# Scaling the second set of normed tokens from units already turned in PSUM

**Profiler page.** One profiled execution on the slowest core, in us unless ns is written; L12 is line 12 of the kernel. 1 busy time (PEld: TensorE's weight loads), 2 busy tenths in 40 slices (PEclk: granted clock), 3 DMA queues, 4 the chain that ended last, 5 costly groups with the idle time before them and its releaser, 6 DMA issues.

```text
span 1899.9 us, 26256 instructions
## 1 busy us (share of the span) xinstructions
PE 1874.5 (99%) x10688; PEld 1587.0 (84%) x10688; DVE 1337.0 (70%) x1826; ACT 1004.9 (53%) x1462; POOL 39.0 (2%) x47
## 2 busy tenths in 40 slices
PE   7999999999999999999999999999999999999998
PEld 3899888999888998988788887788888888778887
DVE  5788789888789878855755566755566555786555
ACT  3465544564544655444544456554455444666444
POOL 1300000000000000000000000000000000000000
PEclk9999999999999999999999999999999999999999
DMA  9645675535676644465567754367755776536775
GB/s 364 223 147 182 222 241 195 188 124 174 221 246 198 211 156 134 155 220 187 161 219 225 225 190 144 133 210 220 228 197 181 226 226 213 182 111 197 226 230 166
DMA packets 123319, 375.17 MB, mean 197 GB/s; under 512 B 14080, under 2 KB 32640, under 8 KB 122432
## 3 DMA queue, kind: packets, MB, share of 16 engines
q1 hardware_dynamic: 118320, 352.11, 56.0%
q0 software_dynamic: 4592, 19.90, 3.0%
q10 hardware_dynamic: 288, 1.51, 0.2%
HBM read 360.87 MB, written 10.49 MB: 195 GB/s over the span
## 4 chain that ended last, share of the span: by engine, by line
PE 92%; DVE 5%; ACT 1%; DMA 1%; issue 1%; SPq 0%; DVEq 0%; ACTq 0%
PE PS L676 28%; PE PS L678 27%; PE PS L677 27%; DVE w_lo L2110 2%; PE PS L850 1%; PE PS L869 1%; DMA raw<-weights 1%; PE PS L1258 1%; ACT w_hi L1512 1%; PE PS L1091 1%; PE PS L959 1%; PE PS L1247 1%; PE PS L940 1%; PE PS L859 0%; PE PS L813 0%
## 5 line engine op out<-in xcount | busy, mean ns | idle before, releaser
L2110 DVE TENSOR_TENSOR w_lo<-raw,w_hi 128x1024 fp32r<-128x1024 f32 x600 | 731.7, 1233 | 390.9 <-ACT w_hi L1512 389.4
L1512 ACT ACTIVATE w_hi<-raw 128x1024 fp32r<-128x1024 f32 x600 | 625.3, 1057 | 446.9 <-DMA raw<-weights 443.9
L676 PE MATMUL PS<-w_hi,h_hi 128*128 128x512 f32 (+1 forms) x1280 | 494.9, 387 | 2.1 <-DVE w_lo L2110 1.3
L678 PE MATMUL PS<-w_hi,h_lo 128*128 128x512 f32 (+1 forms) x1280 | 488.4, 382 | 0.0
L677 PE MATMUL PS<-w_lo,h_hi 128*128 128x512 f32 (+1 forms) x1280 | 488.1, 381 | 0.0
L676 PEld LDWEIGHTS PS<-w_hi,h_hi 128*128 128x128 f32 x1280 | 240.7, 188 | 54.8 <-issue 5.1
L678 PEld LDWEIGHTS PS<-w_hi,h_lo 128*128 128x128 f32 x1280 | 240.7, 188 | 47.2
L677 PEld LDWEIGHTS PS<-w_lo,h_hi 128*128 128x128 f32 x1280 | 240.9, 188 | 45.5 <-issue 1.0
L676 PE MATMUL PS<-h_hi,w_hi 128*128 128x256 f32 x896 | 258.3, 288 | 0.7 <-issue 0.3
L676 PE MATMUL PS<-w_hi,g_hi 128*128 128x512 f32 (+1 forms) x656 | 257.1, 392 | 0.1
L677 PE MATMUL PS<-h_lo,w_hi 128*128 128x256 f32 x896 | 253.4, 283 | 0.0
(11 more groups left out here) (302 smaller groups left out, 1663.8 us busy)
## 6 DMA issues: line engine op xcount, KB each, us to landing
raw<-weights SPq DMA_DIRECT2D x610, 512.0 KB, 3.9
act_mem<-arena SPq DMA_DIRECT2D x144, 64.0 KB, 3.0
arena<-act_mem SPq DMA_DIRECT2D x36, 256.0 KB, 3.6
qk<-weights POOLq DMA_DIRECT2D x12, 512.0 KB, 4.2
v<-weights POOLq DMA_DIRECT2D x12, 512.0 KB, 5.1
x<-weights SPq DMA_DIRECT2D x8, 512.0 KB, 8.0
qk<-cond_in POOLq DMA_DIRECT2D x2, 1024.0 KB, 5.1
arena<-arena SPq DMA_DIRECT2D x32, 64.0 KB, 2.6
```

The lines of the kernel that those rows point to most:

```text
L676: pe.matmul(dst, hi, m_hi_, start=first, stop=False, **kw)
L678: return pe.matmul(dst, lo, m_hi_, start=False, stop=last, **kw)
L1512: nc.scalar.activation(w_hi[:, r, :], raw[:, r, :], ACT.Copy).then_inc(w_hi_ready, 1)
L2110: V.tensor_tensor(w_lo[:, r, :], raw[:, r, :], f32(w_hi[:, r, :]), ALU.subtract).then_inc(w_lo_ready, 1)
```

**Starting point.**

| what | value |
|---|---|
| time, median of 3 runs | 1902.87 us (1902.48 to 1903.45) |
| span of the profiled execution | 1899.9 us |
| TensorE matmul busy | 1874.5 us, 99% of the span |
| VectorE busy | 1337.0 us, 70% |
| ScalarE busy | 1004.9 us, 53% |
| TensorE's part of the chain that ended last | 92% |

**Reference program.**

```python
def rmsnorm(x, g):
    xf = x.astype(jnp.float32)
    y = xf * lax.rsqrt(jnp.mean(xf * xf, axis=-1, keepdims=True) + RMS_EPS)
    return (y * g.astype(jnp.float32)).astype(x.dtype)

# end of layer 0
h = h + FFN_RESIDUAL_WEIGHT * swiglu(rmsnorm(h, ffn2_norm[0]), ...)
kv = rmsnorm(h, kv_norm) @ kv_w               # shared keys and values
...
# start of layer 1
h = h + FFN_RESIDUAL_WEIGHT * swiglu(rmsnorm(h, ffn1_norm[1]), ...)
```

**Patch.** The four calls of `turn_unit(4, ...)` in TensorE's `keys_values` are gone. VectorE reads set 4 from the banks 2 to 5 in which set 3 was turned, and reads banks 2 and 3 first, ahead of `rope(4)`. TensorE waits for those two reads before it writes the first slot of the second key block into banks 2 and 3; the wait that stood later, ahead of the values, is gone.

```diff
                 k0, k1, v0 = range(c, c + 12, BLOCK)
+                pe.wait_ge(unit_gained, UNITS * 4 + 2)
                 wide_slot(k1, 0, (2, 3), kv_hi, kv_lo)
-                turn_unit(4, 0, 6)
                 wide_slot(k1 + 1, 1, (2, 3), kv_hi, kv_lo)
                 turn_qk(4, (0, 1))
-                wide_slot(k1 + 2, 2, (2, 3), kv_hi, kv_lo)
-                turn_unit(4, 1, 7)
-                wide_slot(k1 + 3, 3, (2, 3), kv_hi, kv_lo)
-                turn_unit(4, 2, 4)
-                pe.wait_ge(unit_gained, UNITS * 4 + 2)
-                wide_slot(v0, 0, (6, 7), kv_hi, kv_lo)
-                turn_unit(4, 3, 5)
-                wide_slot(v0 + 1, 1, (6, 7), kv_hi, kv_lo)
+                wide_block(k1, (2, 3), 2, 4, kv_hi, kv_lo)
+                wide_block(v0, (6, 7), 0, 2, kv_hi, kv_lo)
                 turn_qk(5, (2, 3))
...
-                dve.wait_ge(unit_turned, UNITS * s + u + 1)
+                dve.wait_ge(unit_turned, UNITS * X_OF_SET[s] + u + 1)
...
+                gain_unit(4, 0, 2)
+                gain_unit(4, 1, 3)
                 rope(4)
                 split(k1 + AHEAD)
-                gain_unit(4, 0, 6)
                 split(k1 + 1 + AHEAD)
+                gain_unit(4, 2, 4)
                 low_unit(4, 0)
                 split(k1 + 2 + AHEAD)
-                gain_unit(4, 1, 7)
+                gain_unit(4, 3, 5)
+                low_unit(4, 1)
                 split(k1 + 3 + AHEAD)
-                low_unit(4, 1)
-                gain_unit(4, 2, 4)
+                low_unit(4, 2)
                 rope(5)
                 split(v0 + AHEAD)
-                gain_unit(4, 3, 5)
-                low_unit(4, 2)
                 split(v0 + 1 + AHEAD)
                 low_unit(4, 3)
```

**Effect.** The edit hardly moved the run time (+0.22%).

The changed kernel takes 1908.2 us (median of 10 runs, 1905.99 to 1911.54). The kernel before, run beside it on the same chips, takes 1903.73 us (1902.44 to 1908.11). The ratio is 1.0022 with a 95% interval of 1.0013 to 1.0030: slower by 0.22%, or 4.2 us (the two medians alone differ by 4.5).

What follows compares the result with a forecast made beforehand. The prediction took TensorE to bound the kernel where the change acts: a new wait of 4.3 us less 1.8 us for four removed turned units, some 2.5 us more, gives 1905.4 us, range 1904.0 to 1908.0.

Steps and rivals of the forecast that it cites:

- What the turns are worth: TensorE at the boundary: each of four removed turned units costs 0.44 us between matmuls, 1.8 us in all on the path.
- The wait: TensorE before the second key block: stands still about 4.3 us until VectorE has read banks 2 and 3 for set 4.
- Nothing of the wait is won back, nothing else waits: After the second key block's start: later slots are ready in time either way; VectorE's other moved work has slack.
- The sum is plus 4.3 less 1.8, some 2.5 us: Whole kernel: TensorE's standstill of 4.3 us less 1.8 for four removed turns gives 1905.4 us, 0.13% slower.
- the likeliest case: Whole kernel: 1905.4 us, 0.13% slower, with no clock loss counted; 64% for a time within 0.2%.
- the rival way: TensorE's clock falls to 0.50 after the new standstill, costing 2 us more: 1907.4 us; slower was given 32%.

**Why the prediction was right on the wait and left out the clock.**

The kernel became slower because TensorE, which bounds it, stands still for 4.5 us before the second key block, and its clock is then halved for some microseconds. In the profiled execution of the changed kernel the stretch from the boundary's last turned unit to the next feed-forward grew from 35.51 to 40.88 us. The wait cost 4.49 us and the matmuls behind it, most of them at half clock, took 2.75 too long; that leaves 1.87 for what the removed turns gave back (4.49 + 2.75 - 1.87 = 5.37). With VectorE's two reads moved ahead of the boundary's weight splits, and nothing else altered, the wait and the clock's fall are gone and the kernel takes 1901.34 us beside 1903.93 of the kernel before, ratio 0.9990 (0.9982 to 0.9999).

- **What the turns are worth: right.** The prediction took 0.44 us for each turned unit from the starts of the matmuls around it, 1.8 for four. The stretch is 1.94 us shorter with the turns gone and no wait, and the sum above leaves 1.87.
- **The wait: right.** It was read as 4.3 us. TensorE would arrive one slot of matmuls before the old first turn, and VectorE's two reads stand behind a split that waits for ScalarE. Measured were 4.49, 4.08 and 4.56 us in the three profiled executions that have this wait, two of the changed kernel and one with the four turns put back into it; the view of waits says 4.3, 3.9 and 4.4.
- **Nothing of the wait is won back, nothing else waits: right.** In the changed kernel no other wait of TensorE appears between 1400 and 1470 us.
- **The failed step: "The sum is plus 4.3 less 1.8, some 2.5 us".** It held the clock at 1.00 for the likeliest case, gave no reason why a standstill of 4.3 us should leave it there, and kept the fall for the rival way, at 2 us. The rival came true. Each of the three executions with the wait shows the clock at 0.50 behind it, and the matmuls there took 2.75, 1.75 and 1.76 us too long, of which 0.13 is the restart and the rest the clock. With the wait filled by 18 matmuls of no use the clock stayed at 1.00 and the stretch was 2.56 us over before: that is the sum that was forecast, and in these runs it holds only where TensorE is kept busy.
- **The time.** The forecast was 1905.4 us, 0.13% slower, with 64% for a time inside a band of 0.2% and 32% for slower; measured is 0.22% slower, 0.13% to 0.30%, so the less likely side came out, though the interval reaches over the band's edge. The ratio on the earlier median of 1902.87 us gives 1907.1, inside the range of 1904.0 to 1908.0 and next to the 1907.4 that the forecast gave for the rival way; it lies in the range because that was drawn wide enough for the clock's fall, not because the sum was right. The later median of 1908.2 lies just above it, and the kernel before had moved up too, by 0.9 us. The stretch's loss in two executions, 5.37 and 3.94 us, lies on both sides of the timed 4.2.

That the clock's price varies with no change in the program can be seen in two executions of the changed kernel. In one the clock fell while TensorE stood still, and 13 matmuls were slowed, from the first on; in the other it fell when TensorE had started again, and nine were slowed, from the third on. With the four turns put back it fell after the restart too, nine were slowed, and the price was again the smaller one. The Trainium skill, page "TensorE: Matmul & The Clock Gate", section "Part 1: The HAM clock gate (the "warmup" mystery)", says that the chip halves TensorE's clock after it has been idle, and that the moment of the change is not tied to the kernel's own start but differs between runs. The traces agree: the clock is at 0.50 behind each of the three standstills (3.9 to 4.4 us by the view of waits), and it fell at another moment in one execution of the same kernel than in the other.

**What to carry to other kernels.**

When work is taken off the busiest engine by reusing a buffer, read in the timeline when the buffer's last reader gets to it in its engine's program order. Here 1.9 us of work were saved and a wait of 4.5 us bought, and moving two instructions up on an engine with slack kept the saving without the wait. Price a standstill of TensorE as its length plus the matmuls behind it that run at half clock: here a wait of 4.1 to 4.6 us cost another 1.75 to 2.75. Standstills of lengths between these and the 0.2 us that was left with the wait filled were not tried.

**What the runs showed of the hardware that was not expected.**

The clock can fall after TensorE is at work again. In the second execution of the changed kernel the granted clock was still 1.00 when TensorE restarted at 1431.75 us, and it fell to 0.50 while the third matmul ran. With the four turns put back it fell while the second one ran.

The start-up of the kernel, which the change doesn't touch, moves the time by as much as the change does. In six profiled executions the boundary's last turned unit began between 1413.74 us and 1418.30 us, and the order of these times is that of the granted clock over the first 100 us. The earliest (the changed kernel) and the latest (the one with the wait filled), windows of the first 100 us:

```profile
0.00:100.00 100.00, 86.24 (x667) 62.74 (x668) 66.48 (x115) 42.40 (x61) 23.14 (x17) 0.98 0.75 287
```

```profile
0.00:100.00 100.00, 86.85 (x629) 61.19 (x630) 63.18 (x108) 39.14 (x54) 23.12 (x17) 0.91 0.73 281
```

A clock of 0.91 in place of 0.98 over 100 us is 7 us of full-speed time, of which 4.6 show up at the boundary. The spread is there by the end of these windows: the first four matmuls of the attention's values (line 869, `PS<-v,arena`) began at 98.47 us in the one and at 103.31 in the other. Behind the stretch of the change the six executions agree, with 449.3 to 449.7 us to the end. This is what blurs single times by some microseconds; a stretch measured between two matmuls of the same execution is free of it. Why the clock differs in the start-up was not tried.
